# Interleaved first tiles, moved weight roundings and differences, and an early root table in a two-block transformer kernel

### Which function is being tuned?

```python
def rms_norm(x, gain):                      # ahead of every stage
    xf = x.astype(jnp.float32)
    y = xf * lax.rsqrt(jnp.mean(xf * xf, axis=-1, keepdims=True) + RMS_EPS)
    return (y * gain.astype(jnp.float32)).astype(x.dtype)

def hybrid_layer(x, gain, w_in, f_bias, w_branch, w_out):
    h = rms_norm(x, gain)
    proj = jnp.einsum('bsd,de->bse', h, w_in)
    ...
    return x + jnp.einsum('bsd,de->bse', merged, w_out)

def swiglu(h, w_in, w_out):
    g, u = jnp.split(h @ w_in, 2, axis=-1)
    return (jax.nn.silu(g) * u) @ w_out

def conv_module(u, prm):
    ...
    y = layer_norm(y, prm["conv_ln_g"], prm["conv_ln_b"])
    return jax.nn.silu(y)
```

### What does the change do?

At the head of the b1 branches, of both b2 mixers and of all feed-forwards, the first four output tiles are multiplied in the order of a new list FIRST, and each tile's weights are waited for when it is first used. VectorE makes the splits of tiles 2 and 3 at turns 4 and 5 of its loop over h. The roundings of tiles 0 and 1 move on ScalarE to the places in ROUND_AT (by default ahead of squares 6 and 7), and for stages not in that list VectorE's splits move ahead of the last two additions to x in the stage before. Roundings of tiles 2 and 3 stand ahead of the loop that makes h in every stage. A small root at the start of each norm loads its table. In the attention of b2.0 the convolution norm's root, scale and silu stand earlier; in b2.1 the rounding and split of the last projection chunk stand earlier.

```diff
--- before.py
+++ after.py
@@ -63,6 +63,10 @@
     MODS[place] = [divmod(c, MT // 2) for c in range(done, done + n_mods)]
 assert sum(n for _, n in MOD_PLACES) == MT
 
+FIRST = ([(0, 0), (0, 1), (1, 0), (1, 1), (0, 2), (1, 2), (2, 0), (2, 1), (2, 2), (0, 3), (1, 3), (2, 3)]
+         + [(k, i) for k in range(3, KD - 2) for i in range(PARTS)] + [(k, i) for i in range(PARTS) for k in (KD - 2, KD - 1)])
+ROUND_AT = {"b1.0": (KD - 1, KD - 1), "b2.0.n1": (0, 0), "b1.1": (KD - 2, KD - 2), "b2.1.n2": (KD - 2, KD - 2)}
+
 def fillers(nm):
 
 
@@ -76,7 +80,7 @@
         for j in range(12):
             out[j + 1].append(("merge", l, j))
     elif nm == "b2.0.att":
-        for at, kind in ((1, "mean"), (2, "center"), (3, "square"), (4, "var"), (12, "root"), (13, "scale"), (14, "silu")):
+        for at, kind in ((1, "mean"), (2, "center"), (3, "square"), (4, "var"), (5, "root"), (6, "scale"), (12, "silu")):
             out[at].append((kind, 0, 0))
         for at, c in ((12, 0), (13, 1)):
             out[at].append(("split", 0, c))
@@ -317,6 +321,7 @@
         csil = sb("csil", [P, KD, GW])
         mods = sb("mods", [P, 2, MT, 2])
         mscale = sb("mscale", [P, KD, 2])
+        warm = sb("warm", [P, 1])
         mod_rows = sb("mod_rows", [P, 2, 256])
         AREAS = ((2 * KD * TOK, 2 * KD * TOK + 2 * KH * TOK), (2 * KD * TOK + 2 * KH * TOK + PARTS * KH * P, SLAB))
         psum = ctx.enter_context(nc.psum_tensor("psum", [P, BANKS, BANK], F32))
@@ -741,6 +746,34 @@
                         E.name_next(f"w{c}")
                     mm.then_inc(piece_multiplied, 1)
                     E.step(piece_multiplied, label if t % per == per - 1 or t == tiles - 1 else None)
+
+            def first_features(names, rhs, N):
+
+                per = BANK // N
+                accs, chunks = {}, {}
+                for k, i in FIRST:
+                    if k == 0:
+                        if i % 2 == 0:
+                            chunks[i // 2] = next_chunk()[0]
+                        if i % per == 0:
+                            accs[i // per] = take(names[i // per])
+                        pe.wait_ge(weights_split, piece_of[chunks[i // 2]] + i % 2 + 1)
+                    r_hi, r_lo, ready = rhs[k]
+                    if E.new(ready):
+                        pe.wait_ge(*E.at(ready))
+                    c = chunks[i // 2]
+                    q = piece_of[c] + i % 2
+                    out = accs[i // per][:, N * (i % per):N * (i % per) + N]
+                    last = k == KD - 1
+                    nc.tensor.matmul(out, mixer_hi(q)[:, k, :], r_hi, start=(k == 0 and i % per == 0), stop=False)
+                    nc.tensor.matmul(out, mixer_hi(q)[:, k, :], r_lo, start=False, stop=False)
+                    mm = nc.tensor.matmul(out, mixer_lo(c)[:, k, P * (i % 2):P * (i % 2) + P], r_hi, start=False,
+                                          stop=(last and i % per == per - 1))
+                    if last:
+                        if i % 2:
+                            E.name_next(f"w{c}")
+                        mm.then_inc(piece_multiplied, 1)
+                        E.step(piece_multiplied, names[i // per] if i % per == per - 1 else None)
 
             def tokens3(nm, c, lhs, halves, toks, first=0, close=True):
 
@@ -1054,16 +1087,15 @@
 
                 def first_pieces():
 
-                    for i in range(PARTS):
-                        vacated(i)
-                    pe.wait_ge(weights_split, piece_number(nm, 0, PARTS))
-                    for k in range(KD):
+                    for k, i in FIRST:
+                        if k == 0:
+                            vacated(i)
+                            pe.wait_ge(weights_split, piece_number(nm, 0, i) + 1)
                         if E.new(f"{nn}.h{k}"):
                             pe.wait_ge(*E.at(f"{nn}.h{k}"))
-                        for i in range(PARTS):
-                            mm = passes(piece_number(nm, 0, i), i, k, KD, x_hi, x_lo)
-                            if k == KD - 1:
-                                mm.then_inc(piece_multiplied, 1)
+                        mm = passes(piece_number(nm, 0, i), i, k, KD, x_hi, x_lo)
+                        if k == KD - 1:
+                            mm.then_inc(piece_multiplied, 1)
 
                 x_hi, x_lo = [h_hi[:, k, 0:N] for k in range(KD)], [h_lo[:, k, 0:N] for k in range(KD)]
                 u_hi, u_lo = [hidden_hi[:, k, 0:N] for k in range(KH)], [hidden_lo[:, k, 0:N] for k in range(KH)]
@@ -1110,6 +1142,7 @@
                 for o in range(KD):
                     q = piece_number(nm, 1, 2 * KH + o)
                     occupant[q % BANKS] = f"{nm}_o1.{o}"
+                state["bank"] = piece_number(nm, 1, 2 * KH) % BANKS
                 state["c"] += 2 * (KH + KD)
                 E.count[piece_multiplied.name] = piece_number(nm, 1, PIECES)
 
@@ -1161,13 +1194,17 @@
                 def branch_projections(br):
                     for part in "qkvg":
                         for j in range(2):
+                            if (br, part) == (0, "q"):
+                                if j == 0:
+                                    first_features([f"{nm}.q00.0", f"{nm}.q01.0"], rhs, SEQ)
+                                    if l == 1:
+                                        turn_beside("b1.1", (state["bank"] + 5) % BANKS)
+                                continue
                             c, w = next_chunk()
                             if part == "v":
                                 tokens3(f"{nm}.v{br}{j}", c, rhs, (0, 1), range(QT))
                             else:
                                 features3(f"{nm}.{part}{br}{j}", c, rhs, SEQ, 2)
-                            if l == 1 and (br, part, j) == (0, "q", 0):
-                                turn_beside("b1.1", (state["bank"] + 6) % BANKS)
                 for br in range(2):
                     branch_projections(br)
                     if br < 2:
@@ -1234,10 +1271,12 @@
                         spread_pieces("b2.0.lora", i)
                     convolve(MODS["b2.0.conv"])
                     rotate_pieces("b2.0.lora")
-                c, w = next_chunk()
-                features3("b2.0.in", c, rhs, TOK, 2, first=2 * j)
                 if j == 0:
-                    turn_beside("b2.0.nm", (state["bank"] + 5) % BANKS)
+                    first_features([f"b2.0.in.{i}" for i in range(4)], rhs, TOK)
+                    turn_beside("b2.0.nm", (state["bank"] + 3) % BANKS)
+                if j > 1:
+                    c, w = next_chunk()
+                    features3("b2.0.in", c, rhs, TOK, 2, first=2 * j)
                 if 1 <= j <= 3:
                     sum_piece("b2.0.lora", 2 * j - 2)
                     sum_piece("b2.0.lora", 2 * j - 1)
@@ -1298,10 +1337,12 @@
             rhs = normed("b2.1.nm", TOK)
             state["rotating"] = 7
             for j in range(3):
-                c, w = next_chunk()
-                features3("b2.1.in", c, rhs, TOK, 2 if j < 2 else 1, first=2 * j, close=j < 2)
                 if j == 0:
-                    turn_beside("b2.1.nm", (state["bank"] + 5) % BANKS)
+                    first_features([f"b2.1.in.{i}" for i in range(4)], rhs, TOK)
+                    turn_beside("b2.1.nm", (state["bank"] + 3) % BANKS)
+                if j == 2:
+                    c, w = next_chunk()
+                    features3("b2.1.in", c, rhs, TOK, 1, first=4, close=False)
                 if j == 1:
                     for p in (0, 1):
                         sum_piece("b2.1.heads", p)
@@ -1349,9 +1390,11 @@
             def norm(nm, ahead=None):
 
                 N = NORM_N[nm]
+                A(warm[:, :], C("eps"), ACT.Sqrt).then_inc(rooted, 1)
+                act.wait_ge(rooted, E.step(rooted))
                 for k in range(KD):
-                    if k == KD - 1 and ahead:
-                        for i in range(2):
+                    for i, at in enumerate(ROUND_AT.get(nm, (KD - 2, KD - 1))):
+                        if ahead and k == at:
                             ahead(i)
                     if BEFORE[nm] and E.new(f"{BEFORE[nm]}{k}"):
                         act.wait_ge(*E.at(f"{BEFORE[nm]}{k}"))
@@ -1391,9 +1434,8 @@
             def modulate(nm, l, which, N, ahead):
 
 
-                if which != 1:
-                    for i in (2, 3):
-                        ahead(i)
+                for i in (2, 3):
+                    ahead(i)
                 if E.new(f"{nm}.mscale"):
                     act.wait_ge(*E.at(f"{nm}.mscale"))
                 for k in range(KD):
@@ -1406,19 +1448,15 @@
                         act.wait_ge(shifted, E.step(shifted))
                     A(h_hi[:, k, 0:N], squares[:, k % 4, 0:N], ACT.Copy).then_inc(shifted, 1)
                     act.wait_ge(shifted, E.step(shifted, f"{nm}.hi{k}"))
-                    if which == 1 and k == 3:
-                        for i in (2, 3):
-                            ahead(i)
 
```

(41 more changed lines are left out.)

### What does the profiler show before the change?

The page is one execution under the profiler, slowest core; times in us unless marked ns, Lnnn a source line. Parts: engine busy times, 40 slices in busy tenths (PEclk is TensorE's granted clock), DMA queues, the critical chain, the costliest instruction groups (busy, mean ns, idle before and its releaser), DMA issues.

```text
span 2773.1 us, 39801 instructions
## 1 busy us (share of the span) xinstructions
PE 2595.8 (94%) x16410; PEld 2156.8 (78%) x16410; DVE 1279.5 (46%) x1920; ACT 964.4 (35%) x1533; POOL 89.0 (3%) x97
## 2 busy tenths in 40 slices
PE   6988999988998999989998899999899998988999
PEld 6976888987886888867555688887788886856899
DVE  3555624466625433343666343333443333356554
ACT  3334504235505212243245422222421224345433
POOL 0000000000000000000650000000000000000000
PEclk9999998999998999989999999999999998999999
DMA  5434444435543232312363323222323231441453
GB/s 202 160 129 160 168 153 166 150 133 183 183 152 107 83 107 102 102 62 91 132 238 137 119 97 120 80 92 83 122 88 102 95 110 61 149 157 64 143 197 114
DMA packets 62530, 353.09 MB, mean 127 GB/s; under 512 B 14368, under 2 KB 17441, under 8 KB 26273
## 3 DMA queue, kind: packets, MB, share of 16 engines
q1 hardware_dynamic: 62368, 350.81, 36.3%
HBM read 349.73 MB, written 1.05 MB: 126 GB/s over the span
## 4 chain that ended last, share of the span: by engine, by line
PE 86%; DVE 7%; ACT 4%; issue 1%; DMA 1%; ACTq 0%; SPq 0%; DVEq 0%
PE psum L700 16%; PE psum L1035 15%; PE psum L1037 15%; PE psum L1036 15%; PE psum L737 7%; PE psum L739 6%; PE psum L738 6%; DVE ring_lo L1872 2%; DVE slab L1992 1%; PE psum L771 1%; PE psum L765 1%; PE psum L766 1%; ACT w_hi L1374 1%; PE psum L905 1%; ACT squares L1404 1%
## 5 line engine op out<-in xcount | busy, mean ns | idle before, releaser
L1035 PE MATMUL psum<-h_hi,w_hi 128*128 128x512 f32 (+1 forms) x1408 | 516.5, 367 | 25.0 <-DVE h_lo L1852 17.6
L1036 PE MATMUL psum<-h_lo,w_hi 128*128 128x512 f32 (+1 forms) x1408 | 515.4, 366 | 0.0
L1037 PE MATMUL psum<-h_hi,w_lo 128*128 128x512 f32 (+1 forms) x1408 | 515.2, 366 | 0.0
L2006 DVE TENSOR_TENSOR w_lo<-wring,w_hi 128x1024 fp32r<-128x1024 f32 (+1 forms) x240 | 318.1, 1329 | 335.2 <-ACT w_hi L1513 335.0
L1513 ACT ACTIVATE w_hi<-wring 128x1024 fp32r<-128x1024 f32 (+1 forms) x240 | 272.5, 1142 | 510.7 <-PE psum L1037 509.6
L737 PE MATMUL psum<-h_hi,w_hi 128*128 128x256 f32 (+1 forms) x1304 | 409.6, 314 | 39.2 <-DVE h_lo L1852 23.5
L739 PE MATMUL psum<-h_hi,ring_lo 128*128 128x256 f32 (+1 forms) x1304 | 399.7, 307 | 0.0
L738 PE MATMUL psum<-h_lo,w_hi 128*128 128x256 f32 (+1 forms) x1304 | 399.6, 306 | 0.0
L1872 DVE TENSOR_TENSOR ring_lo<-wring,w_hi 128x1024 fp32r<-128x1024 f32 x192 | 226.8, 1222 | 317.3 <-ACT w_hi L1374 316.8
L1035 PEld LDWEIGHTS psum<-h_hi,w_hi 128*128 128x128 f32 x1408 | 269.3, 191 | 67.5 <-issue 16.7
L737 PEld LDWEIGHTS psum<-h_hi,w_hi 128*128 128x128 f32 x1304 | 251.0, 193 | 69.5 <-issue 28.2
(11 more groups left out here) (148 smaller groups left out, 2879.6 us busy)
## 6 DMA issues: line engine op xcount, KB each, us to landing
wring<-in_w_b_ffn_in SPq DMA_DIRECT2D x88, 1024.0 KB, 4.9
wring<-in_w_mod SPq DMA_DIRECT2D x72, 1024.0 KB, 4.9
wring<-in_w_b_ffn_out SPq DMA_DIRECT2D x64, 704.0 KB, 4.1
wring<-in_w_b_merge SPq DMA_DIRECT2D x24, 1024.0 KB, 4.9
wring<-in_w_b_out SPq DMA_DIRECT2D x16, 1024.0 KB, 4.8
wring<-in_w_b_in SPq DMA_DIRECT2D x16, 1024.0 KB, 4.9
wring<-in_w_b_q SPq DMA_DIRECT2D x12, 1024.0 KB, 4.8
wring<-in_w_b_k SPq DMA_DIRECT2D x12, 1024.0 KB, 5.1
```

Of the source, the lines that this page charges most:

```text
L1035: nc.tensor.matmul(acc, wh[:, k, :], rhs_hi[k], start=(k == 0), stop=False)
L1036: nc.tensor.matmul(acc, wh[:, k, :], rhs_lo[k], start=False, stop=False)
L1037: return nc.tensor.matmul(acc, wl[:, k, :], rhs_hi[k], start=False, stop=(k == n - 1))
L2006: V.tensor_tensor(part_piece(w_lo, q, i), raw_piece(c, i), part_piece(w_hi, q, i).bitcast(F32), ALU.subtract).then_inc(weights_split, 1)
```

### What were the times without the change?

| what | value |
|---|---|
| time, median of 3 runs | 2773.56 us (2772.46 to 2774.91) |
| profiled execution | 2774.93 us, span 2773.1 us |
| granted TensorE clock, mean | 0.967 |
| TensorE matmul busy | 2595.8 us, 94% |
| VectorE busy | 1279.5 us, 46% |
| ScalarE busy | 964.4 us, 35% |
| chain that ended last | PE 86%, DVE 7%, ACT 4%, issue 1%, DMA 1% |

### What did the forecast say?

The prediction took TensorE to bound the kernel, with the change acting where it idles. Gains of 49 us less 20 for the serial chain gave net 29 us less: 2745 us, 80% range 2724 to 2763.

### What happened to the run time?

New time over old: 0.9952, so close to no change.

The changed kernel takes 2758.91 us (median of 6 runs, 2754.04 to 2765.82) against 2773.56 us before (6 runs, 2768.16 to 2774.91). The ratio is 0.9952, 95% interval 0.9935 to 0.9968: faster by about 14.6 us, half of what was forecast. The profiled execution took 2760.51 us, its span is 2758.7 us.

The account below looks back on a forecast made before the run.

Parts of the forecast that it names:

- serial chain: Four stages' norms: last additions to x wait behind weight differences, square 7 about 5 us later each, 20 us lost in all.
- Interleaving at the b2 mixers: Heads of two b2 mixers: four interleaved tiles keep TensorE busy while rests of h arrive, 10 us saved at each.
- Interleaving at the b1 layers: Two b1 heads: four interleaved tiles keep TensorE busy while rests of h arrive, 5 us saved at each.
- Weight rests in the feed-forward: Four feed-forward heads: freeing tile 0 early takes about 6 of the 7.5 us of w_lo waits.
- table loads, early roundings and rests of h: Table loads off the path 3 us; early rounding in first feed-forward 2; rests ahead of splits 1 at each of four.
- The earlier convolution norm: Attention of b2.0: the convolution norm's earlier root, scale and silu save about 4 us.
- The last projection chunk: Second b2 mixer: earlier rounding and split of this chunk; the prediction has no term for it.

### Why the prediction had the direction right and the gain twice too large

The change gains 14.6 us (2773.56 to 2758.91). The main cause of the gain is the interleaving of the first four tiles: with these tiles multiplied one after the other again, everything else kept, the kernel took 2783.42 us, 24.5 us more, and was slower than before the change (ratio 1.0033, 1.0018 to 1.0049). The main cause of its being small is the serial chain that the change builds between ScalarE and VectorE ahead of four norms: with the weight differences back in the norm the kernel took 2734.42 us, 24.5 us less. The forecast had both. It said 28.6 us, and what it lacked above all is a wait for a transfer that the change made in the second b2 mixer: the sum put nothing for it, and it costs 7.0 us.

- **Interleaving at the b2 mixers, forecast 10 us at each: right.** The first mixer's products got 9.1 us shorter, and 9.5 longer again when the tiles were put one after the other. The second's got 2.9 shorter, and 9.8 where the last projection chunk was late again (below). Only part of this is waiting for the rests of h (what its rounding leaves, made tile by tile), by which the forecast explained it. Of the 9.1 us that the first 96 matmuls of the head gain, some 5.4 are such waits, with the restarts behind them; 3.8 are matmuls at the lower clock level, 32 of them one tile after the other and 13 interleaved. In 8 us of the slow first tile TensorE did 12 matmuls at a granted clock of 0.50, interleaved 32 at 0.89. The forecast reckoned 0.23 us for every matmul, as at the full clock; that its size held all the same is in part luck.
- **Interleaving at the b1 layers, forecast 5 us at each: too much.** The second layer's products gained 3.8 us. The first's gained 0.1 in the profiled run, and 4.1, 3.5 and 4.4 in the profiles of three kernels that kept the interleaving. In the run without the gain one transfer of merge weights held the chain for 7.48 us, against 5.00 in one of the three; that is 2.5 us of it, and a granted clock of 0.91 over the next 30 us (1.00 in the other) goes with more.
- **The serial chain, forecast 5 us in each of four norms: right.** The norms grew by 5.3, 5.4, 2.2 and 5.4 us, and with the differences put back into the norm they took 22.3 us less, between 5.2 and 5.8 each; the third had been 2 to 3 us longer than the others before the change. VectorE's queue holds the last two additions to x behind weight differences; those need roundings which ScalarE issues behind squares 4 and 5, and then behind square 6, which needs the addition. Last square after first sum: 4.5 us before, 9.2 after.
- **Weight rests in the feed-forward, forecast 6 us: a little too small.** TensorE's waits for weight differences there fell from 7.5 to 1.9 us, and the four feed-forwards' products got 7.9 us shorter. The final norm with the first feed-forward's norm gained 6.1 us and the last one 2.9, where the forecast had at most some 7 for both (table loads, early roundings and rests of h). No run undid these parts of the change, so their causes are read from the two traces and not shown.
- **The earlier convolution norm, forecast 4 us: wrong.** With its root, scale and silu at their old places in the first mixer's attention, that mixer's products took 318.26 us against 317.83 in the changed kernel. The forecast took the old wait of 5.0 us for the rests of h as removable. It went, but silu and the roundings now stood ahead of ScalarE's copies of the probabilities, and TensorE waited 6.3 us for those, 2.8 before. A move within one in-order queue pays with what it overtakes.
- **The last projection chunk, left out of the sum: the step that failed most.** In the second b2 mixer the change rounds the last chunk of the input projection after the fifth modulation chunk instead of the ninth. The forecast put this at nothing, without a reason. The chunk's transfer had not landed; ScalarE waited 11.7 us for it, and TensorE 9.5 us for the copy of a modulation row behind it. With that rounding and its difference put back alone the kernel took 2749.17 us, and the mixer's products were 7.0 us shorter. The profile before has what was needed to see it, in ScalarE's timeline the copy of the fifth modulation row, and in the chain that ended last the transfer:

```profile
2434.68 0.38 ACT L1474 ACTIVATE mod_rows<-psum 128x256 f32<-128x256 f32 x1 [4.23 <-PE psum L700]
...
2439.74 7.29 DMA wring<-in_w_b_in
```

The fifth copy ended at 2435.06 and the transfer at 2447.03, 12.0 us later; that is nearly the 11.7 us which ScalarE then waited.

The two failed steps, the chunk and the convolution norm, come to 11 us of the 14 missing (7.0 and 4). The b1 layers lack 6 more in the profiled run, and the feed-forwards and the chain give some 4 back. What stays open is why a transfer of merge weights holds the chain for 7.5 us in one run and 5.0 in another, and why the granted clock over the 20 us behind the wait for the last chunk was 0.90 in the changed kernel and 0.59 in the one with the tiles one after the other.

### What carries over to other kernels?

Where a matrix engine starts at the pace in which its inputs are made, interleave enough output tiles that each input feeds more work than it takes to make; here this also gave the full clock back sooner (0.89 against 0.50 over 8 us of a head). When an instruction is moved earlier in an in-order queue, ask what it waits for at its new place and which instructions now stand behind it: here the 24.5 us that interleaving gave were matched by two additions placed behind weight differences at four stages, and a rounding placed ahead of its data cost 7 more. Cut the two traces at the same points in every stage: a change in many places is then a table of gains and losses, where the total shows only their small sum.

### What was not expected of the hardware?

A slow head costs twice, and the busy time hides both. With the first tiles of the first b2 mixer one after the other, so that each rest of h feeds three matmuls, TensorE is shown busy for 6.39 of 8 us and did only 12 matmuls, at a granted clock of 0.50. Matmuls that follow one another there start 0.43 us apart, so 12 of them need 5.2 us; the other 2.8 go to waits and the restarts behind them, of which the busy time leaves 1.6 to be seen. Interleaved, the clock stood at 0.89 in the second stretch after the first product, and matmuls at the full clock start 0.23 us apart.

A table load on ScalarE cost its own time and no more here: the load at 14.06 us took 1.28 and the root behind it began at 15.35, as ScalarE's timeline after shows:

```profile
13.82 0.22 ACT L1632 ACTIVATE csil<-prm 128x16 f32<-128x16 f32 x1
14.06 1.28 ACT L1393 ACT_TABLE_LOAD   x1
15.35 0.20 ACT L1393 ACTIVATE warm<-cst 128x1 f32<-128x1 f32 x1
```

The Trainium skill's page "ScalarE: Activation LUTs", section "What ACT_TABLE_LOAD costs", has 1283 ns for the load, which agrees, and 1380 ns more for a drain. This trace shows no such drain, and the measurement decides here: the silu ahead of the load ended at 14.04 and the load began at 14.06.
